# Convolution chunk 6's taps moved to VectorE, and two constant products before the banded attention's first value product

## The edit

The 31 taps of chunk 6 are computed on VectorE as 31 multiply or multiply-add operations over 128x192, in two alternating sums that one addition joins; six of the 31 stand before the last additions of `conv_in`, the rest after the last GLU chunk. Chunk 6's `replicate`, its ScalarE copy, its tap products and its `conv_sum` go. Chunk 7's `replicate` now stands first after `conv_in`, and the average takes chunk 6 last. A further table column per tap is loaded with the other vectors. In the banded attention two products of constants, 256 columns each, go to an unused bank ahead of the first value product.

```diff
+BY_ROWS, ROWS_AHEAD = KC - 2, 6
...
-                if m > MOVED:
-
-                    pe.wait_ge(rep_copied, m - MOVED)
...
             def mean_of(m):
 
-                pe.wait_ge(conv_copied, m + 1)
-                return mm(ps[:, MEAN_BANK, 0:MID], c_("ones1024"), conv_y[:, m, :], start=m == 0, stop=m == KC - 1,
+                if m == BY_ROWS:
+                    pe.wait_ge(rows_done, 1)
+                else:
+                    pe.wait_ge(conv_copied, min(m + 1, KC - 1))
+                return mm(ps[:, MEAN_BANK, 0:MID], c_("ones1024"), conv_y[:, m, :], start=m == 0, stop=m == BY_ROWS,
                           skip_group_check=True)
...
-            replicate(KC - 2)
+            replicate(KC - 1)
             mean_of(2)
             conv_taps(4)
             conv_taps(5)
             mean_of(3)
-            replicate(KC - 1)
             mean_of(4)
-            conv_taps(KC - 2)
+            conv_taps(KC - 1)
             mean_of(5)
-            conv_taps(KC - 1)
-            mean_of(KC - 2)
-            mean_of(KC - 1).then_inc(stat_ready, 1)
+            mean_of(KC - 1)
+            mean_of(BY_ROWS).then_inc(stat_ready, 1)
...
+            def fill_wait(times):
+
+                for _ in range(times):
+                    mm(ps[:, OT_BANK, 0:2 * P], ident, c_("ident", 2 * P), start=True, stop=True, skip_group_check=True)
+
...
                     if v == 0:
                         pe.wait_ge(acc_read, ATT_AFTER["band"])
+                        fill_wait(2)
                     pe.wait_ge(turned_copied, u + 1)
...
             conv_sum(3)
-            copy_replicas(KC - 2)
+            copy_replicas(KC - 1)
             exp_and_ln()
             conv_sum(4)
             conv_sum(5)
-            copy_replicas(KC - 1)
-            conv_sum(KC - 2)
             conv_sum(KC - 1)
...
+            rows = [conv_y[:, BY_ROWS, :], tmp[:, 3, BANK // 2:BANK // 2 + MID]]
+            row_steps = []
+
+            def conv_rows(first, end):
+
+                for j in range(first, end):
+                    to, src, tap = rows[j % 2], glu[:, BY_ROWS, FIRST_TAP + 1 + j:FIRST_TAP + 1 + j + MID], v_("conv_row", j)
+                    if j >= 2:
+                        dve.wait_ge(dve_step, row_steps[j - 2])
+                        ins = V.scalar_tensor_tensor(to, src, tap, to, ALU.mult, ALU.add)
+                    elif j == 1:
+                        ins = V.tensor_scalar(to, src, tap, None, ALU.mult)
+                    else:
+                        dve.wait_ge(glu_ready, BY_ROWS + 1)
+                        ins = V.tensor_scalar(to, src, tap, v_("conv_b_dw_2", BY_ROWS), ALU.mult, ALU.add)
+                    ins.then_inc(dve_step, 1)
+                    me.n += 1
+                    row_steps.append(me.n)
+
             wait_rstd()
             for m in range(KC):
                 for i in range(2):
                     t, o = 2 * m + i, OUT0["conv_in"] + 2 * m + i
                     split_lo(TILE0["conv_in"] + t + AHEAD)
+                    if m == KC - 1 and i == 1:
+                        conv_rows(0, ROWS_AHEAD)
                     dve.wait_ge(half_read, HALF0["conv_in"] + t + 1)
...
+            conv_rows(ROWS_AHEAD, CONV)
+            dve.wait_ge(dve_step, row_steps[-1])
+            V.tensor_tensor(rows[0], rows[0], rows[1], ALU.add).then_inc(rows_done, 1)
```

More of the change, by code:

```diff
@@ L255 @@
         ("conv_ln_g_2", 8), ("conv_ln_b_2", 8), ("conv_b_pw2_2", 8),
-        ("norm_kv_2", 8), ("norm_final_2", 8), ("conv_taps", KC * SHIFTS * TAPS_A_SHIFT)]
+        ("norm_kv_2", 8), ("norm_final_2", 8), ("conv_taps", KC * SHIFTS * TAPS_A_SHIFT),
+        ("conv_row", CONV)]
 VCOL = {}
@@ L696, in build @@
         conv_copied = sem("conv_copied")
+        rows_done = sem("rows_done")
         scaled = sem("scaled")
@@ L1324, in conv_taps @@
                 else:
-                    pe.wait_ge(rep_copied, m - MOVED + 1)
+                    pe.wait_ge(rep_copied, 1)
                 if m == 0:
@@ L1332, in conv_taps @@
                 elif m >= 1:
-                    pe.wait_ge(conv_copied, m - 1 if m == KC - 2 else m)
+                    pe.wait_ge(conv_copied, m)
                 for q in range(TAPS_A_SHIFT):
@@ L1818, in copy_replicas @@
             def copy_replicas(m):
-                act.wait_ge(rep_ready, m - MOVED + 1)
+                act.wait_ge(rep_ready, 1)
                 A_(replicas(m)[:, :, 0:REP].rearrange("p (b i) n -> p b i n", b=2),
@@ L1824, in conv_sum @@
             def conv_sum(m):
-                act.wait_ge(conv_summed, m + 1)
+                act.wait_ge(conv_summed, min(m + 1, KC - 1))
                 A_(conv_y[:, m, :], ps[:, conv_bank(m), 0:MID], ACT.Identity, bias=v_("conv_b_dw_2", m))\
@@ L2675 @@
     w["conv_taps"] = np.ascontiguousarray(shifts.transpose(2, 3, 1, 0, 4))
+    w["conv_row"] = np.ascontiguousarray(w["conv_w_dw_2"][0][:, BY_ROWS * P:(BY_ROWS + 1) * P])
     for name, n in VECS:
```

## The program it belongs to

```python
CONV_WIDTH = 31

def conformer_conv(x, w_pw1, b_pw1, w_dw, b_dw, ln_g, ln_b, w_pw2, b_pw2):
    a = jax.nn.glu(x @ w_pw1 + b_pw1, axis=-1)
    y = lax.conv_general_dilated(
        a, w_dw[:, None, :].astype(a.dtype), window_strides=(1,),
        padding=((CONV_WIDTH - 1, 0),),
        dimension_numbers=('NWC', 'WIO', 'NWC'),
        feature_group_count=D_MODEL) + b_dw
    y = jax.nn.silu(layernorm(y, ln_g, ln_b))
    return y @ w_pw2 + b_pw2

def banded_sink_attention(q, k, v, sinks, rel_bias):
...
    s = jnp.where(mask[None, :, None, None], s + bias, NEG_INF)
    sink = sinks.astype(jnp.float32).reshape(N_KV_HEADS, GROUP, 1, 1)
    m = jnp.maximum(jnp.max(s, axis=-1, keepdims=True), sink)
    p = jnp.exp(s - m)
    probs = p / (jnp.sum(p, axis=-1, keepdims=True) + jnp.exp(sink - m))
    o = jnp.einsum('bnhgqk,bnkhd->bnqhgd', probs.astype(v.dtype), v_band)
    return o.reshape(B, S, N_HEADS * HEAD_DIM)
```

## The kernel as it stood

| what | value |
|---|---|
| median time of 3 runs | 858.01 us (855.5 to 858.07) |
| the profiled execution's own time | 855.9 us |
| its span, slowest core (core 7) | 854.1 us |
| spans of the 8 cores | 847.1 to 854.1 us |
| PE busy | 828.5 us, 97% |
| DVE busy | 564.7 us, 66% |
| ACT busy | 444.2 us, 52% |
| share of TensorE in the chain that ended last | 88% |

### Its profile

How to read it: one execution, slowest core, us unless ns; L and a number is a source line. 1 busy time by engine, 2 the same in 40 slices (tenths; PEclk the granted TensorE clock), 3 DMA queues, 4 the chain that set the end, 5 groups by cost and what they waited for, 6 DMA issues and landing times.

```text
span 854.1 us, 14421 instructions; the slowest of 8 cores (847.1 to 854.1 us)
## 1 busy us (share of the span) xinstructions
PE 828.5 (97%) x5698; PEld 712.5 (83%) x5698; DVE 564.7 (66%) x1010; ACT 444.2 (52%) x829; POOL 13.4 (2%) x18
## 2 busy tenths in 40 slices
PE   9999999999999899999999999889999999999997
PEld 5977778899889799999999888679999999864345
DVE  4846465867867688998988776178888877650001
ACT  5664333454756366644656654377666665431221
POOL 0300020000000000000000000000000000000000
PEclk9999999999999999999999999989999999998999
DMA  8944801336755077776776557237999977589994
GB/s 257 262 141 129 129 27 50 101 124 176 209 162 175 12 193 194 205 229 203 213 210 214 161 161 210 86 99 237 327 315 328 330 249 223 192 312 326 325 329 168
DMA packets 57378, 170.65 MB, mean 200 GB/s; under 512 B 7088, under 2 KB 17920, under 8 KB 57312
## 3 DMA queue, kind: packets, MB, share of 16 engines
q1 hardware_dynamic: 56256, 166.38, 62.5%
q0 software_dynamic: 1056, 3.36, 2.7%
HBM read 165.43 MB, written 1.84 MB: 196 GB/s over the span
## 4 chain that ended last, share of the span: by engine, by line
PE 88%; DVE 4%; SPq 3%; ACT 2%; issue 2%; DMA 1%; DVEq 0%; ACTq 0%
PE ps L800 31%; PE ps L802 14%; PE ps L890 9%; PE ps L792 4%; PE ps L794 4%; PE ps L793 4%; PE ps L861 3%; PE ps L863 3%; PE ps L862 3%; SPq L743 2%; PE ps L1337 2%; PE ps L1014 1%; PE ps L974 1%; PE ps L1134 1%; DVE w_lo L1984 1%
## 5 line engine op out<-in xcount | busy, mean ns | idle before, releaser
L1984 DVE TENSOR_TENSOR w_lo<-raw,w_hi 128x1024 fp32r<-128x1024 f32 x171 | 207.4, 1219 | 19.4 <-ACT w_hi L1492 17.6
L1492 ACT ACTIVATE w_hi<-raw 128x1024 fp32r<-128x1024 f32 x171 | 178.4, 1049 | 57.9 <-PE ps L863 17.9
L800 PE MATMUL ps<-h_x,w_hi 128*128 128x448 f32 (+1 forms) x624 | 194.8, 376 | 6.6 <-DVE h_x L2484 4.0
L802 PE MATMUL ps<-h_x,w_lo 128*128 128x224 f32 (+1 forms) x624 | 163.5, 262 | 0.0
L800 PE MATMUL ps<-a_x,w_hi 128*128 128x448 f32 x448 | 143.1, 378 | 1.7 <-DVE w_lo L1984 1.1
L800 PEld LDWEIGHTS ps<-h_x,w_hi 128*128 128x128 f32 x624 | 118.4, 190 | 15.3 <-issue 5.4
L802 PEld LDWEIGHTS ps<-h_x,w_lo 128*128 128x128 f32 x624 | 120.7, 193 | 0.0
L802 PE MATMUL ps<-a_x,w_lo 128*128 128x224 f32 x448 | 118.0, 263 | 0.0
L800 PE MATMUL ps<-mid_x,w_hi 128*128 128x384 f32 x352 | 102.5, 364 | 0.9 <-DVE mid_x L2017 0.9
L800 PEld LDWEIGHTS ps<-a_x,w_hi 128*128 128x128 f32 x448 | 84.0, 187 | 10.3 <-DVE w_lo L1984 2.4
L802 PE MATMUL ps<-mid_x,w_lo 128*128 128x192 f32 x352 | 88.5, 251 | 0.0
(11 more groups left out here) (324 smaller groups left out, 1237.0 us busy)
## 6 DMA issues: line engine op xcount, KB each, us to landing
raw<-in_weights SPq DMA_DIRECT2D x189, 512.0 KB, 4.6
raw_more<-in_weights SPq DMA_DIRECT2D x40, 512.0 KB, 12.7
raw_last<-in_weights SPq DMA_DIRECT2D x25, 512.0 KB, 14.9
raw_token<-in_weights SPq DMA_DIRECT2D x16, 512.0 KB, 15.0
raw_const<-in_weights SPq DMA_DIRECT2D x10, 512.0 KB, 17.6
h<-in_weights SPq DMA_DIRECT2D x10, 512.0 KB, 18.8
raw_hidden<-in_weights SPq DMA_DIRECT2D x8, 512.0 KB, 14.0
raw_ends<-in_weights SPq DMA_DIRECT2D x5, 512.0 KB, 18.6
```

What stands on the lines that cost most here:

```text
L800: mm(ps[:, o % 4, 0:2 * n].rearrange("p (a n) -> p a n", a=2), w_hi[:, t % RING, s], both(k), start=first, stop=False, skip_group_check=True)
L802: return mm(ps[:, o % 4, 0:n], w_lo[:, t % RING, s], x_hi[:, k, c0:c0 + n], start=False, stop=last, skip_group_check=True)
L1492: A_(like_raw(t, w_hi[:, t % RING, :]), raw_tile(t), ACT.Copy).then_inc(w_hi_ready, 1)
L1984: V.tensor_tensor(like_raw(t, w_lo[:, t % RING, :]), raw_tile(t), like_raw(t, f32(w_hi[:, t % RING, :])), ALU.subtract)\
```

## A guess before measuring

The prediction took TensorE to bound the convolution stage after `conv_in`, and priced half clock in the banded attention. About 857.5 less 4.2 (convolution) less 2 (clock) gave 851.5 us, likely between 847.5 and 855.5.

## On the chip

New time over old: 0.9959, so close to no change.

| | before | after |
|---|---|---|
| median time | 857.22 us (6 runs, 855.5 to 858.07) | 853.38 us (6 runs, 852.32 to 854.15) |
| ratio | | 0.9959, 95% interval 0.9944 to 0.9973 |
| profiled execution, its span on the slowest core | 855.9 us, 854.1 us (core 7) | 853.02 us, 851.2 us (core 1) |
| spans of the 8 cores | 847.1 to 854.1 us | 844.1 to 851.2 us |
| PE, DVE, ACT busy | 828.5, 564.7, 444.2 us | 822.1, 578.0, 442.7 us |

The kernel became 3.8 us faster, 0.4%.

A forecast was written before the change was run, and what follows sets the result against it.

The forecast's parts named there:

- the first term: Convolution stage after `conv_in`: one chunk's tap products, 2.77 us, and one `replicate`, 1.48 us, leave TensorE's path; 4.2 us go.
- the second: Banded attention: less idle time and the stage's shift may keep the clock up, saving 2 us on average.
- TensorE bounds the convolution stage and the removed work counts in full: Convolution stage after `conv_in`: TensorE waits for DMA until 537.06, then works without pause to the last average; 4.2 us go.
- VectorE has room for the chunk's 31 taps: Convolution stage: 26 late VectorE operations take about 9.3 us, ending about 544; TensorE wants the sum about 547.5.
- the feared 0.6 us: Convolution on VectorE: steps take 0.6 instead of 0.36 us, chain ends about 550.5; with another clock fall, about 859 us.
- The constant products fit into TensorE's wait and may keep the clock up: Banded attention: two products, about half a microsecond, fit the 1.17 us wait and cost nothing; clock kept up, one half.
- a full clock in the band is worth 4 us at the end, 2 us on average: Banded attention: half clock for about 10 us costs some 4 us; given one half on the slowest core, 2 us.
- Every other stage should only shift: All stages besides the convolution and banded attention: they only shift, with no gain or loss of their own.

## Review

### Why the prediction was right, and where it was not

The forecast was 851.5 us, some 6 us less than before: 4.2 us from the convolution and 2 us from TensorE's clock in the banded attention. Measured were 3.8 us, from 857.22 to 853.38 us; the first term came, the second did not.

The main cause of the measured 3.8 us is the convolution stage: one chunk's tap products and one `replicate` (the products that make its shifted copies) went off TensorE's path, and the stage became 4.7 us shorter in the mean of the cores (18.0 to 13.4 us). With this part alone, without the constant products, the kernel took 852.14 us against 856.14 us before, ratio 0.9955; the whole change has 0.9959.

- TensorE bounds the convolution stage and the removed work counts in full, 4.2 us: right. The trace gives 4.7 us; the copies' DMA also landed some 0.4 us sooner after the first `replicate` (2.9 us against 3.3 us on the two slowest cores).
- VectorE has room for the chunk's 31 taps: right. It was forecast to be done at 544 and TensorE to need the sum at 547.5. On the slowest core it was done at 541.74 and read at about 546 us. A step that waits for the sum two steps back came every 0.33 us, so the feared 0.6 us did not come.
- The constant products fit into TensorE's wait and may keep the clock up, one half likely: they do both. They took 1.03 us, twice what was reckoned, inside the wait of 1.17 us. Half clock went from 10.2 us to none on five of the eight cores, and the kernel with the new convolution and without them had the half clock back on all eight, for 6.8 or 10.2 us. They do not always suffice: in the profiles of the three kernels with them 15 of 24 cores stayed at full clock there, in those of the three without them none of 24.
- The step that failed is the next: that a full clock in the band is worth 4 us at the end, 2 us on average. The value products of the banded attention did take 3 us less, but the gain did not pass. On the slowest core after, weights stream in without a gap from the value tiles until 838.9 us, with a DMA share of 0.98 to 1.06 in the 5 us windows from 760 to 835 us and 288 to 353 GB/s. Over the eight cores the last weights landed in the mean 80.3 us after the first value product before and 81.1 us after, 81.0 us with the new convolution alone and 80.2 us with the constant products alone: the stream takes as long whatever TensorE saves beside it. The products behind the band had been only just behind that stream: before, the last product of weights and its turn (the two transposes of its result) were done 2.8 to 4.7 us after the last weights landed, and the products and the turn that can only follow this landing take 2.8 us by themselves (2.38 and 0.38 us in the chain of the kernel without the constant products). So nothing was left to earn on four cores, and 0.7 to 1.9 us on the others. Made 3 us earlier, TensorE waited for weights instead, 1.1 to 3.5 us on every core (0 to 1.1 us before), and on four cores the clock fell there, ahead of the last products. Shown by two pairs: with the constant products alone the kernel gained nothing (858.64 us against 856.14 us, ratio 1.0023); with only half of the last stage's weights loaded the whole change was worth 6.7 us (855.91 to 849.22 us), and the same halving gave the kernel before nothing (ratio 0.9994).
- "Every other stage should only shift" failed too, by about 1 us. In the feed-forward block after the convolution each core keeps one of two paces, 142 or 145 ns from matmul record to matmul record, which makes 204.6 to 206.1 us or 207.6 to 209.0 us from the last average of the convolution to the value tiles. In the profiles of the three kernels with the old convolution 7 of 24 cores had the slower one, in those of the three with the new one 16 of 24. At 3 us each that is 9/24 of 3 us, about 1.1 us in the mean core. 4.7 less 1.1 is 3.6 us, near the 3.8 us measured. That the change caused the shift is argued from these counts, of one profile for each kernel, and not shown.

The rows from which the prediction read the half clock, 765 to 775 us before, have a DMA share of 0.96 and 0.98 beside it, and it priced only the clock. Here a share that near 1 with TensorE busy meant that two limits lay close together. The Trainium skill, DMA: Bandwidth & Descriptors, section Specifications, puts a core's share of HBM at about 358 GB/s; the windows of 288 to 353 GB/s after, 326 GB/s in the mean from 760 to 835 us, are 80 to 99% of that. By that figure alone about a tenth would have been left, and single windows lie above it (401 GB/s at 835 to 840 us before); that there was no room is shown by the measured pairs and not by the page.

Reckoned by the Trainium skill, TensorE: Matmul & The Clock Gate, section Terms, a throttled time costs about that time multiplied by the withheld share of the clock; for 10.2 us at half this gives an estimate of 5.1 us. The runs with half of the last stage's weights loaded show 3.6 us (93.9 us from the value tiles to the end with 10.2 us of half clock, 90.3 us with none), and the measurement decides. Part of the difference is waiting: at full clock TensorE also waits 0.45 us within the value products for the softmax's copied probabilities, which it does not at half clock. Where the rest went stays open.

### What to carry to other kernels

Before a saving is counted, look for the second limit behind it up to the end of the kernel: where the DMA share is near 1 while TensorE is busy, see by how much the last product trails the last landing (here 2.8 to 4.7 us) and take off the work that must follow that landing (2.8 us); what is left is all that a faster TensorE can earn beside the stream. A saving made before the stream's start is released, as here in the convolution, moves the stream too and passes; one made beside the running stream did not. To test it, shorten the stream in both kernels and compare the change's worth: here 6.7 us against 3.8 us.

### What the runs showed of the hardware

In the stretches of weight products after the convolution the same program, at a granted clock of 1.00, runs at one of two paces that a core keeps to the end of the block. From the profile after, groups by line and shape between 640 and 690 us (count, busy us, mean ns), first core 1, then core 7:

```profile
L803 PE MATMUL ps<-mid_x,w_hi 128*128 128x384 f32 x138 | 40.1, 364 | 0.0
L805 PE MATMUL ps<-mid_x,w_lo 128*128 128x192 f32 x138 | 34.7, 252 | 0.0
...
L803 PE MATMUL ps<-mid_x,w_hi 128*128 128x384 f32 x136 | 38.8, 359 | 0.0
L805 PE MATMUL ps<-mid_x,w_lo 128*128 128x192 f32 x136 | 34.0, 250 | 0.0
```

The 384-column products differ by 5 ns, no wait is recorded, and over the block it comes to 3 us. Which core has which pace changes from kernel to kernel; what sets it was not tried.

The clock fell in the band stage although TensorE had been at work just ahead of it, 3.39 of 5 us, in the kernel before and in the one with the new convolution and without the constant products. With these in the wait it had worked 4.34 of 5 us, and the clock stayed up on the slowest core of the whole change and of the constant products alone; on that of the whole change with halved loads it had worked 4.34 us too, and the clock fell for 3.4 us. The longest wait just ahead of the fall was 1.17 us. And constant products in a wait may give their gain back: where TensorE then waited for the last weights, the clock fell at the very end instead, and the last 20 records took 4.54 us on the slowest core, against 2.38 us on that of the kernel without the constant products.
